# Gate/up and down projections of four feed-forward layers as chained seven-product block multiplications

### Which function is being tuned?

```python
def _swiglu(x, w_gu, w_down):                 # w_gu 1024 x 5632, w_down 2816 x 1024, float32
    gate, up = jnp.split(x @ w_gu, 2, axis=-1)
    return (jax.nn.silu(gate) * up) @ w_down
h = _layernorm(ALPHA * h + _swiglu(h, ffn_w_gu[i], ffn_w_down[i]), ln_ffn_g[i], ln_ffn_b[i])
```

### Which lines change?

Gate and up of a hidden tile (tiles 3 to 21) become one 2 x 2 block multiplication: weight blocks are (depth half) x (gate or up), each 4 depths x 128 channels; the tokens are two halves of 256. Seven products per tile take 4 depths x 3 parts = 12 matmuls of 256 columns each. Sums of token blocks are formed once per layer from a float32 copy (XF) of the transposed input that ScalarE writes; VectorE forms four sums of weight blocks per tile, in two places (first_sums, second_sums). Intermediate results are copied from PSUM (ScalarE, three 256-column copies per tile) and products are accumulated further into the same region; VectorE makes three 256-column combinations per tile. The last product of gate (gate_end) of a tile is issued behind the first product of the next tile. The down projection of hidden tiles 0 to 17 is now three chunks of six, 21 products of 18 matmuls of 512 columns, in a form where products also accumulate in PSUM, so that each is added to X once; tiles 18 to 21 stay plain. Down products are put between the seven of a gate/up tile. The rings of raw, high and low weights have different sizes and tables of their own, and weight pieces are 512, 1024 or 1536 elements instead of 2048.

```diff
...
-CHUNK = 8
 HIDDEN = D_FF // P
-REST = HIDDEN - 2 * CHUNK
+CHUNK = 6
+CHUNKS = 3
+DEPTH = CHUNK // 2
+REST = HIDDEN - CHUNKS * CHUNK
+FIRST_W = 3
+NW = HIDDEN - FIRST_W
+NST = 7 * CHUNKS
+QUARTER = 512
+STEP = DEPTH * 512
+TOK = 256
 QR, KVR = 384, 256
 ROPE, NOPE = 64, 128
-RING = 6144
+RAW_RING = 7168
+HI_RING = 6656
+MIX_RING = 6144
 HALF = 512
 ALPHA = 4.0 ** 0.25
 LN_EPS, RMS_EPS = 1e-5, 1e-6
...
-for _i in range(7):
-    FFN_ORDER += [("st", _i), ("gu", CHUNK + 1 + _i)]
-for _i in range(5):
-    FFN_ORDER += [("gu", 2 * CHUNK + _i), ("st", 7 + _i)]
-FFN_ORDER += [("gu", HIDDEN - 1), ("st", 12), ("st", 13)]
-DOWN_AT = len(FFN_ORDER)
-FFN_UNITS = DOWN_AT + 2 * len(DOWN)
-
-
-PRODUCTS = (((0, 0), (0, 1), 1, (1, 1), 0, ((0, 0, -1), (0, 1, 1))),
...
+FIRST_ADD = (0, 1, 2, 5)
+OPENS = (0, 1, 6)
+CLOSES = (5, 3, 6)
+
+
+ST_LOADS = ((0, 0, 1), (1, 1, 4), (3, 2, 4), (2, 5, 6))
+
+
+def product_counts():
...
-            def strassen(q):
-
-                off, i = begin_unit(), q % 2
-                pe.wait_ge(asum_lo, q + 1)
-                for r in range(2):
-                    b, rows = 4 + 2 * i + r, slice(r * P, (r + 1) * P)
-                    claim(b)
-                    for k in range(4):
-                        cols = slice(off + k * HALF, off + (k + 1) * HALF)
-                        release(pe.matmul(bank[b][:], AH[i][:, k, rows], whi[:, cols], start=k == 0, stop=False))
-                        pe.matmul(bank[b][:], AL[i][:, k, rows], whi[:, cols], start=False, stop=False)
-                        ins = pe.matmul(bank[b][:], AH[i][:, k, rows], wlo[:, cols], start=False, stop=k == 3)
-                    ins.then_inc(acc_done, 1)
-                    accs.add()
-                    freed[b] = (acc_free, accs.n)
+            def strassen(f, q, r):
+
+                n, i = NST * f + q, q % 7
+                off = PIECES[PIECE[f, q]][3]
+                left_hi, left_lo = AH[n % 2], AL[n % 2]
+                if r == 0:
+                    pe.wait_ge(asum_lo, n + 1)
+                    pe.wait_ge(bsum_lo, n + 1)
+                b, rows = (4 if i in (0, 2, 4, 5) else 6) + r, slice(r * P, (r + 1) * P)
+                claim(b)
+                for k in range(DEPTH):
+                    cols = slice(off + k * HALF, off + (k + 1) * HALF)
+                    pe.matmul(bank[b][:], left_hi[:, k, rows], whi[:, cols], start=i in OPENS and k == 0, stop=False, skip_group_check=True)
+                    pe.matmul(bank[b][:], left_lo[:, k, rows], whi[:, cols], start=False, stop=False, skip_group_check=True)
+                    ins = pe.matmul(bank[b][:], left_hi[:, k, rows], wlo[:, cols], start=False, stop=i in CLOSES and k == DEPTH - 1, skip_group_check=True)
+                ins.then_inc(st_done, 1)
+                freed[b] = (st_free, 2 * n + r + 1)
+
+            def quad(out, off, xh, xl, start=False, stop=False, skip_group_check=True):
+
+                for k in range(4):
+                    cols = slice(off + k * P, off + (k + 1) * P)
+                    release(pe.matmul(out, whi[:, cols], xh[:, k, :], start=start and k == 0, stop=False, skip_group_check=True))
+                    pe.matmul(out, whi[:, cols], xl[:, k, :], start=False, stop=False, skip_group_check=True)
+                    ins = pe.matmul(out, wlo[:, cols], xh[:, k, :], start=False, stop=stop and k == 3, skip_group_check=True)
+                ins.then_inc(product_done, 1)
+
+            def gate_end(f, j):
+
+                i, w = j % 2, hidden_count(f, j)
+                pe.wait_ge(corner_done, 3 * w)
+                quad(bank[2 * i][:, FIRST], place_of(f, j, "t34"), XH[:, 4:8, SECOND], XL[:, 4:8, SECOND], stop=True)
+                freed[2 * i] = freed[2 * i + 1] = (silu_done, 2 * w)
+
+            def step_of(f, j):
+
+                i, w = j % 2, hidden_count(f, j)
+                A, B, C = bank[2 * i][:, FIRST], bank[2 * i + 1][:, SECOND], bank[2 * i + 1][:, FIRST]
+                claim(2 * i)
+                claim(2 * i + 1)
+                pe.wait_ge(lo_ready, LOWS[f, j, "b11"])
+                quad(A, place_of(f, j, "b11"), XH[:, 0:4, FIRST], XL[:, 0:4, FIRST], start=True)
+                if j > FIRST_W:
+                    gate_end(f, j - 1)
+                pe.wait_ge(lo_ready, LOWS[f, j, "t12"])
+                if j == FIRST_W:
+                    pe.wait_ge(s_lo, 4 * f + 1)
+                quad(C, place_of(f, j, "t12"), D5H, D5L, start=True)
+                pe.wait_ge(copied, 3 * w - 2)
+                if j == FIRST_W:
+                    pe.wait_ge(s_lo, 4 * f + 2)
+                quad(A, place_of(f, j, "t12") + QUARTER, S2H, S2L)
+                for q in ST_A.get(j, ()):
+                    strassen(f, q, 0)
+                    if j in ST_B:
+                        strassen(f, q, 1)
+                pe.wait_ge(lo_ready, LOWS[f, j, "b2"])
+                pe.wait_ge(copied, 3 * w - 1)
+                quad(B, place_of(f, j, "b2") + QUARTER, XH[:, 4:8, FIRST], XL[:, 4:8, FIRST])
+                if j == FIRST_W:
+                    pe.wait_ge(s_lo, 4 * f + 3)
+                quad(C, place_of(f, j, "b2"), S4H, S4L, stop=True)
+                pe.wait_ge(t34_lo, w)
+                pe.wait_ge(copied, 3 * w)
+                if j == FIRST_W:
+                    pe.wait_ge(s_lo, 4 * f + 4)
+                quad(A, place_of(f, j, "t34") + QUARTER, S3H, S3L)
+                for q in ST_A.get(j, ()) if j not in ST_B else ():
+                    strassen(f, q, 1)
+                for q in ST_B.get(j, ()):
...
-                    else:
-                        strassen(14 * ffns.n + j)
+                f = ffns.n
+                unit_tiles(2, 0)
+                early_transposes()
+                used_up[0] += 1
+                for j in range(FIRST_W, HIDDEN):
+                    step_of(f, j)
                 ffns.add()
                 ends = list(itertools.accumulate(DOWN, initial=0))
                 groups = [range(a, b) for a, b in zip(ends, ends[1:])]
...
+            def block_sum(f, q):
+
+                i, c = q % 7, q // 7
+                if i not in SUM_AT:
                     return
-                u, before = BLOCK_UNIT[q], BLOCK_UNIT[q - 1]
-                own, prev = UNITS[u][3], UNITS[before][3]
-                dve.wait_ge(raw_ready[u % SEMS], 16 * (u // SEMS + (1 if u % SEMS else 0)))
-                dve.wait_ge(bsum_lo, q)
-                dve.tensor_tensor(BS[:], raw[:, own:own + 2048], raw[:, prev:prev + 2048],
-                                  ALU.add if PRODUCTS[q % 7][4] > 0 else ALU.subtract).then_inc(bsum_ready, 1)
...
-                first, second, sign = PRODUCTS[q % 7][0:3]
-                c = q // 7 % 2
-                if sign:
-                    if q:
-                        dve.wait_ge(asum_lo, 7 * ((q - 1) // 7) + max(i for i in LEFT_SUMS if i <= (q - 1) % 7) + 1)
-                    dve.wait_ge(tile_free, tiles.at())
-                    dve.wait_ge(eh_ready, earlies.at())
-                    dve.tensor_tensor(AS[:], corner(c, *first), corner(c, *second),
-                                      ALU.add if sign > 0 else ALU.subtract).then_inc(asum_ready, 1)
-
...
+            def left_sum(f, q):
+
+                i, n = q % 7, NST * f + q
+                if i not in LEFT_AT:
+                    return
+                dve.wait_ge(asum_lo, n)
+                dve.wait_ge(hf_ready, hidden_count(f, CHUNK * (q // 7) + CHUNK - 1))
+                dve.wait_ge(tile_free, tiles.at())
+                dve.wait_ge(eh_ready, earlies.at())
+                if i == 1:
+                    ins = dve.tensor_tensor(AS[:], corner(n, 1, 1), corner(n, 1, 0), ALU.subtract)
+                elif i == 4:
+                    ins = dve.tensor_tensor(AS[:], corner(n, 0, 0), corner(n, 1, 0), ALU.subtract)
+                else:
+                    dve.wait_ge(asum_ready, left_sums_to(n) - 1)
+                    ins = dve.scalar_tensor_tensor(AS[:], AS[:], -1.0, corner(n, 0, i - 2), ALU.mult, ALU.subtract)
+                ins.then_inc(asum_ready, 1)
+
+            def add_product(f, q, r):
+
+                i, n = q % 7, NST * f + q
+                (th, d), sign = ADDED[i]
+                b = (4 if i in (0, 2, 4, 5) else 6) + r
+                x, op = xhalf(2 * th + r, d), ALU.add if sign > 0 else ALU.subtract
+                dve.wait_ge(st_done, 2 * n + r + 1)
+                if q:
+                    dve.wait_ge(st_free, 2 * n + r)
+                if q // 7 == 0 and i in FIRST_ADD:
+                    ins = dve.scalar_tensor_tensor(x, x, ALPHA, bank[b][:], ALU.mult, op)
+                else:
+                    ins = dve.tensor_tensor(x, x, bank[b][:], op)
+                ins.then_inc(st_free, 1)
+
+            def low_s(dst, src, hi, n):
+
+                dve.wait_ge(s_hi, 4 * ffns.n + n + 1)
+                dve.tensor_tensor(dst, src, hi.bitcast(F32), ALU.subtract).then_inc(s_lo, 1)
+
+            def first_sums(f, j):
+
```

(283 more changed lines are left out.)

447 lines of the change are left out of this document (294 added, 153 removed), and 6 rows, old and new, of the table PRODUCTS.

### What did one profiled run look like?

The page is one execution under the profiler, slowest core; times in us unless marked ns, Lnnn a source line. Parts: engine busy times, 40 slices in busy tenths (PEclk is TensorE's granted clock), DMA queues, the critical chain, the costliest instruction groups (busy, mean ns, idle before and its releaser), DMA issues.

```text
span 2233.3 us, 25027 instructions
## 1 busy us (share of the span) xinstructions
PE 2204.4 (99%) x10154; PEld 1772.9 (79%) x10154; DVE 1061.1 (48%) x1658; ACT 762.1 (34%) x978; POOL 1009.5 (45%) x323
## 2 busy tenths in 40 slices
PE   8999999999999999999999999999999999999998
PEld 7768888888777778888888888888886767888887
DVE  6535035456377451445557431435558525035455
ACT  2553233332344332333322232323323662233331
POOL 4124445554333343554555643545635334445453
PEclk9999999999999999999999999999999999999999
DMA  4223333332221232333323322333415213333332
GB/s 180 76 76 126 115 113 136 105 114 102 94 76 76 76 113 76 132 132 119 112 109 117 115 105 84 132 132 113 137 62 173 83 41 128 118 113 132 114 114 74
DMA packets 38434, 242.70 MB, mean 109 GB/s; under 512 B 4264, under 2 KB 5416, under 8 KB 11824
## 3 DMA queue, kind: packets, MB, share of 16 engines
q1 hardware_dynamic: 35712, 236.21, 29.8%
q10 hardware_dynamic: 2608, 4.88, 0.8%
HBM read 238.41 MB, written 2.67 MB: 108 GB/s over the span
## 4 chain that ended last, share of the span: by engine, by line
PE 95%; DVE 3%; ACT 2%; issue 0%; POOL 0%; DMA 0%; SPq 0%; DVEq 0%; ACTq 0%
PE bank L1184 18%; PE bank L1186 17%; PE bank L1185 17%; PE bank L1474 5%; PE bank L1475 5%; PE bank L1476 5%; PE bank L1234 4%; PE bank L1236 4%; PE bank L1235 4%; PE bank L1373 2%; PE bank L1378 2%; PE bank L1374 2%; PE bank L1273 1%; PE bank L1717 1%; PE bank L1688 1%; PE bank L1295 1%
## 5 line engine op out<-in xcount | busy, mean ns | idle before, releaser
L992 POOL TENSOR_TENSOR wlo<-raw,whi 128x2048 fp32r<-128x2048 f32 (+4 forms) x152 | 713.7, 4700 | 566.1 <-ACT whi L579 566.1
L1184 PE MATMUL bank<-XH,whi 128*128 128x512 f32 x1717 | 676.5, 394 | 1.7 <-DVE dK L1951 0.9
L1186 PE MATMUL bank<-XH,wlo 128*128 128x512 f32 x1717 | 669.0, 390 | 0.0
L1185 PE MATMUL bank<-XL,whi 128*128 128x512 f32 x1717 | 668.3, 389 | 0.0
L1184 PEld LDWEIGHTS bank<-XH,whi 128*128 128x128 f32 x1717 | 322.3, 188 | 84.6 <-issue 17.0
L579 ACT CAST whi<-raw 128x2048 fp32r<-128x2048 f32 (+4 forms) x152 | 288.7, 1901 | 293.8 <-PE bank L1184 164.3
L1186 PEld LDWEIGHTS bank<-XH,wlo 128*128 128x128 f32 x1717 | 322.2, 188 | 68.0
L1185 PEld LDWEIGHTS bank<-XL,whi 128*128 128x128 f32 x1717 | 322.5, 188 | 64.3
L1029 POOL TENSOR_TENSOR AL<-AS,AH 128x1024 fp32r<-128x1024 f32 x40 | 123.6, 3091 | 345.0 <-ACT AH L628 345.0
L2103 DVE TENSOR_TENSOR HF<-sil,bank 128x512 f32<-128x512 f32 x56 | 38.5, 688 | 458.2 <-PE bank L1186 458.2
L1474 PE MATMUL bank<-whi,AH 128*128 128x512 f32 x448 | 174.3, 389 | 0.0
(11 more groups left out here) (298 smaller groups left out, 2879.2 us busy)
## 6 DMA issues: line engine op xcount, KB each, us to landing
raw<-w_ffn_gu SPq DMA_DIRECT2D x88, 1024.0 KB, 4.9
raw<-w_ffn_st SPq DMA_DIRECT2D x56, 1024.0 KB, 4.9
GB<-gb SPq DMA_DIRECT2D x8, 1024.0 KB, 7.0
raw<-w_ffn_dn SPq DMA_DIRECT2D x8, 1024.0 KB, 5.1
raw<-w_diff_in SPq DMA_DIRECT2D x6, 1280.0 KB, 5.7
raw<-w_ev_in SPq DMA_DIRECT2D x6, 1024.0 KB, 4.9
raw<-w_od_in SPq DMA_DIRECT2D x4, 1536.0 KB, 7.1
raw<-w_mla_pair SPq DMA_DIRECT2D x4, 1088.0 KB, 5.6
```

What stands on the lines that cost most here:

```text
L992: pool.tensor_tensor(wlo[:, off:off + size], raw[:, off:off + size], whi[:, off:off + size].bitcast(F32), ALU.subtract).then_inc(lo_ready, 1)
L1184: release(pe.matmul(out, whi[:, off:off + P], xh, start=start, stop=False))
L1185: pe.matmul(out, whi[:, off:off + P], xl, start=False, stop=False)
L1186: return pe.matmul(out, wlo[:, off:off + P], xh, start=False, stop=stop)
```

### How fast was the old version?

| | before |
|---|---|
| time, median of 3 (lowest to highest) | 2235.36 us (2235.17 to 2236.49) |
| span of the profiled execution | 2233.3 us |
| TensorE matmuls busy | 2204.4 us, 99%, 10154 matmuls |
| VectorE busy | 1061.1 us, 48%, 1658 instructions |
| ScalarE busy | 762.1 us, 34%, 978 instructions |
| GpSimd busy | 1009.5 us, 45%, 323 instructions |
| chain that ended last | TensorE 95%, VectorE 3%, ScalarE 2% |
| granted TensorE clock (mean) | 0.998 |
| HBM read | 238.41 MB, 108 GB/s over the span |

### What did the forecast say?

TensorE was taken to bound the feed-forward layers; saving 67 us in gate/up tiles and 5 us in the down projection gives about 2163 us, and waits of 15 to 40 us, 25 likeliest, lead to 2190 us, range 2163 to 2230.

### What happened to the run time?

Change in run time: +6.7%.

| | before | after |
|---|---|---|
| time, median of 4 (lowest to highest) | 2235.27 us (2234.21 to 2236.49) | 2384.81 us (2383.01 to 2388.12) |
| ratio to before, 95% interval | | 1.067 (1.0654 to 1.0685) |
| span of the profiled execution | 2233.3 us | 2384.0 us |
| mean granted TensorE clock | 0.998 | 0.986 |

A forecast was written before the change was run, and what follows sets the result against it.

The forecast's parts named there:

- The gain on TensorE: Feed-forward layers: gate/up tiles at about 10.0 us instead of 10.88 save 67 us; fewer down projection matmuls save 5 us.
- The weight loads: Gate/up matmuls of 256 columns: loading weights does not lengthen their distance of 0.118 to 0.12 us.
- VectorE's load in a step: Tile with a down product: VectorE's listed work sums to 11 to 12 us and fits within TensorE's 14.1 us.
- The other side: Feed-forward steps: VectorE, ScalarE, GpSimd wait in order; each stretches over 1 us, about 2255 us; slower had chance 0.10.
- a rate per element: VectorE's load: times taken from earlier profile rows, such as 2.5 us for a down product's block sum.
- The tightest piece: After a tile's sixth product: VectorE needs 5.7 us, TensorE reaches gate_end in 4.9, so about 0.8 us of wait.
- a little: At a layer's start: a small wait, counted within the 15 to 40 us of waits in all.

### Why was the prediction wrong?

The prediction said 2190 us (2163 to 2230) and gave slower a chance of 0.10. The measured time is 2384.81. A step, in what follows, is one gate/up tile with the down products put into it; there are 76.

**The main cause: VectorE and GpSimd exclude each other.** In the changed kernel every gate/up tile brings four sums of weight blocks, the product of gate and up, and a low part on VectorE with both inputs in SBUF, while GpSimd subtracts low parts, reading SBUF as well. A VectorE instruction of this kind that is issued while GpSimd subtracts does nothing until that subtraction has ended, and the other way round; the profile counts the wait as busy time. A 512-element VectorE instruction takes 0.68 us and up to 2.9 us beside GpSimd. With GpSimd filling zeros instead of subtracting nearly everywhere in the steps, so that it reads nothing there, and all else as it was, VectorE's busy time fell from 1870 to 1446 us and the time from 2384.8 to 2205.8 us (179 us less). With the same subtractions cut in half it fell by 58 us, with nothing left out. A sum cut from 512 to 16 elements still took 2.37 us beside GpSimd and 0.17 us without it.

**The gain on TensorE was told nearly right.** It said that 84 matmuls of 256 columns cost 10.0 us a tile instead of 10.88 for 48 of 512, and that 24 matmuls fall away in the down projection: 72 us in all. The distances in the changed kernel are 0.12 and, in the down products, 0.23 us, so that the gain on TensorE alone is about 62 us: a layer's matmuls take 1596 x 0.12 + 378 x 0.23 us in tiles 3 to 21 and 22.3 us (measured) in the plain down projection, 300.7 in all, against 316.1 measured before, four times. The weight loads did not lengthen the distance of 0.12 us, as forecast.

**The step that failed: VectorE's load in a step, "11 to 12 us", "It fits".** That was VectorE's own work alone, and as such it was about right, if a little high: with GpSimd filling zeros VectorE was busy 10.3 us a step in the mean, and the steps took 281.1 us a layer, 2.7 over the 278.4 of matmuls alone (1596 x 0.12 + 378 x 0.23). What was missing is the time that VectorE stands behind GpSimd; the forecast's sum has no term for GpSimd. In a step with a down product GpSimd subtracts 768 + 512 + 1024 + 1024 elements at 2.25 us per 1000 (768 took 2.29 us, 0.56 of them waiting), about 7.5 us, and most of it falls beside VectorE's instructions with two SBUF inputs. So VectorE was busy 15.7 us a step in the changed kernel, waits included, where TensorE's matmuls need 14.7 (278.4 over 19 steps), and in a fixed order that leaves little room: a step took 17.2 us in the mean.

**The other side was named, by another mechanism.** The prediction's rival to a gain was that the engines wait on each other in order and each step stretches by over 1 us, which would give about 2255 us. The steps did stretch, by 2.5 us each over their matmuls (190 us in all). But the order alone costs little: with GpSimd filling zeros the order is the same, and a step stretches by 0.14 us.

**The rows could have said it.** The mean of the block sum of 2048 elements before was 3275 ns, while the low part of the same size took 2302. The source view of that block sum in the kernel before (duration ns min/median/max):

```profile
L2042 DVE TENSOR_TENSOR BS<-raw x40: 2281/2285/6690, 292.4 to 2172.0; 128x2048 f32<-128x2048 f32 x40
```

So 28 of the 40 took 2.3 us and 12 took 3.4 or 6.7; each of the 12 began beside a GpSimd subtraction and ended 2.15 us behind the end of one, close to the 2.28 us that it takes alone. The prediction took the mean as a rate per element, which hid that it was a wait per instruction. A wait that does not shrink with the size hurts most where one long instruction is replaced by several short ones, and that is what the change did. Before, it did not show in the time: TensorE was busy for 99% of the span, and VectorE idled 10 us of a tile without a down product, some 7 to 8 of one with it.

**The tightest piece was named rightly and mis-sized.** It said that the last gate product would wait some 0.8 us for VectorE's third combination where everything stands together. With the mutual wait that was 52.3 us in 39 waits, 1.3 each; without it 6.6 us in 20 waits, 0.3 each. The larger wait was another, that of a down product for the low part of its weights on VectorE, 93.0 us in 58 waits; it was gone with GpSimd's reads.

**A small loss at the layers' ends.** Outside the steps and the plain down projection the kernel lost 22 us, 1 us a layer of it between the norm of the mixer and tile 3. The larger part lies behind the plain down projection, where VectorE adds its result to X and normalizes, roughly 32 us of work. In the first layer this begins 13.4 us before the last matmul of that projection and not 18.8, since there are four hidden tiles to go through instead of six, so more of it stands out at the end. With GpSimd's reads gone this loss remained. The prediction had called it "a little". That the shorter projection is the reason is read from the trace and was not tried by itself.

**The clock.** It was granted at 1.2 instead of 2.4 GHz for 68 us of the changed kernel's span, against 10 before and 19 with GpSimd's reads gone; 44 of the 68 us lie in the steps, where TensorE waits again and again. At half the clock these 44 cost at most 22 us of the 179; how much it was, no run separates. With the waits gone no low clock was left in the steps, so it is taken here for a consequence of the waits; no run shows it apart from them. Of the 22 us outside the steps, at most 7 are the clock by the same reckoning.

### What carries over to other kernels?

Before work is moved to VectorE, count how much of it has both inputs in SBUF, and add GpSimd's time with SBUF reads in the same stretch: if the sum is over what the bound engine takes, the step can become nearly as long as the sum (10.3 + 7.5 us here, against 17.2 measured). Look at the shortest and the median duration of a group, never the mean alone; where they part from the mean, look for a wait, which goes by the instruction and not by the element. Where both engines must work at once, let VectorE's instructions with a PSUM input fall beside GpSimd's, keep GpSimd's instructions short (cutting them in half gave 58 us back here), or give GpSimd work that reads nothing.

### What did the runs show of the hardware?

- VectorE's TENSOR_TENSOR of 512 elements with both inputs in SBUF: 0.68 us alone, up to 2.9 us beside a GpSimd subtraction of 1024 elements; 16 elements took 0.17 and 2.37 us. With one input in PSUM: 0.68 us in both cases (50 of 136 ran beside a GpSimd subtraction, none took over 0.69 us).
- GpSimd's fills, which only write, held up none of 76 two-input VectorE sums (682 to 693 ns).
- GpSimd's subtraction of 1024 elements waits as well: 2.84 us behind 0.55 us of VectorE's work, 3.81 behind 1.6.
- Matmuls of 256 columns keep a distance of 0.12 us, those of 512 one of 0.227: half the columns cost 53% of the time, so seven products of half the columns save 7% of a tile, not 12.5%.
